# Attention in a hybrid transformer layer: turned probabilities and V held once as plain 32-bit instead of as two rounded parts

### What is the reference?

```python
def softmax_attend(q, k, v):
    s = jnp.einsum('bqhd,bkhd->bhqk', q, k).astype(jnp.float32) * (MLA_QK_DIM ** -0.5)
    probs = jax.nn.softmax(s, axis=-1).astype(v.dtype)
    return jnp.einsum('bhqk,bkhd->bqhd', probs, v)
```

### What was edited?

V is held once as v_f (plain F32); even tiles are copied by ScalarE and odd tiles by VectorE. The turned probabilities are held once as p_t; VectorE copies columns 0 to 511 and ScalarE columns 512 to 1279. The value product is one plain 32-bit product per tile. Semaphore p_high tells of ScalarE's half.

```diff
-        v_parts = put("v_parts", [P, 2, TILES, BANK], F32R, at=kb(72))
-        v_hi, v_lo = v_parts[:, 0], v_parts[:, 1]
+        v_f = put("v_f", [P, TILES, BANK], F32, at=kb(92))
...
-        p_hi = [put(f"p_hi{i}", [P, TOK], F32R, at=kb((120, 141)[i])) for i in range(2)]
-        p_lo = [put(f"p_lo{i}", [P, TOK], F32R, at=kb((125, 146)[i])) for i in range(2)]
+        p_t = [put(f"p_t{i}", [P, TOK], F32, at=kb((120, 146)[i])) for i in range(2)]
...
                 pe.wait_ge(wide_free[g], n)
+                kind, i = wide_names[2 * (n - 1) + g]
+                if kind == "t":
+                    pe.wait_ge(p_high, i + 1)
...
                 for t in range(TILES):
-                    k = slice(t * P, (t + 1) * P)
-
-                    both = acc[:, 0:2 * VD].rearrange("p (a v) -> p a v", v=VD)
-                    pe.matmul(both, p_hi[h % 2][:, k], v_parts[:, :, t, x], start=t == 0, stop=False)
-                    last = pe.matmul(acc[:, 0:VD], p_lo[h % 2][:, k], v_hi[:, t, x], start=False, stop=t == TILES - 1)
+                    if t == BANK // P:
+                        pe.wait_ge(p_high, h + 1)
+                    last = pe.matmul(acc[:, 0:VD], p_t[h % 2][:, t * P:(t + 1) * P], v_f[:, t, x], start=t == 0,
+                                     stop=t == TILES - 1)
...
             def V(t):
-                src = full(act, ("V", t))
-                copy(v_hi[:, t], src).then_inc(v_hi_s, 1)
+                if t % 2 == 0:
+                    src = full(act, ("V", t))
+                    copy(v_f[:, t], src).then_inc(b_free(("V", t)), 1)
...
             def t_(h):
-                src = wide_done(act, ("t", h))[:, 0:TOK]
+                src = wide_done(act, ("t", h))[:, BANK:TOK]
                 if h >= 2:
                     full(act, ("pv", h - 2))
-                copy(p_hi[h % 2][:, :], src).then_inc(p_hi_s, 1)
+                copy(p_t[h % 2][:, BANK:], src).then_inc(p_high, 1)
...
             def V(t):
-                src = full(dve, ("V", t))
-                dve.wait_ge(v_hi_s, t + 1)
-                minus(v_lo[:, t], src, v_hi[:, t]).then_inc(b_free(("V", t)), 1)
+                if t % 2:
+                    src = full(dve, ("V", t))
+                    dve.tensor_copy(v_f[:, t], src).then_inc(b_free(("V", t)), 1)
...
             def t_(h):
-                src = wide_done(dve, ("t", h))[:, 0:TOK]
-                dve.wait_ge(p_hi_s, h + 1)
-                minus(p_lo[h % 2][:, :], src, p_hi[h % 2][:, :]).then_inc(w_free(("t", h)), 1)
+                src = wide_done(dve, ("t", h))[:, 0:BANK]
+                if h >= 2:
+                    full(dve, ("pv", h - 2))
+                dve.tensor_copy(p_t[h % 2][:, 0:BANK], src).then_inc(w_free(("t", h)), 1)
...
-                link(dve, "dve", dve.tensor_scalar(mix[:, x], src[:, 0:VD], stat("sum", h), None, ALU.mult))
-                dve.scalar_tensor_tensor(out=mix[:, x], in0=src[:, VD:2 * VD], scalar=stat("sum", h), in1=mix[:, x],
-                                         op0=ALU.mult, op1=ALU.add).then_inc(b_free(("pv", h)), 1)
+                dve.tensor_scalar(mix[:, x], src[:, 0:VD], stat("sum", h), None, ALU.mult)\
+                    .then_inc(b_free(("pv", h)), 1)
```

More of the change, by code:

```diff
@@ L1554, in build @@
                 turn((kind, i, 1), 7)
-        wide, wide_turns = 0, {}
+        wide, wide_turns, wide_names = 0, {}, []
         for kind, i in STEPS:
@@ L1559, in build @@
                 wide_turns[kind, i] = (wide % 2, wide // 2)
+                wide_names.append((kind, i))
                 wide += 1
@@ L1630, in build @@
                              "wkv_lo_s", "qn_hi_s", "qn_lo_s"))
-        q_raw, q_hi_s, q_lo_s, rot_hi, rot_lo, v_hi_s, k_hi_s, k_lo_s, s_max, p_hi_s, m_hi_s, m_lo_s = (
-            sem(n) for n in ("q_raw", "q_hi_s", "q_lo_s", "rot_hi", "rot_lo", "v_hi_s", "k_hi_s", "k_lo_s", "s_max",
-                             "p_hi_s", "m_hi_s", "m_lo_s"))
+        q_raw, q_hi_s, q_lo_s, rot_hi, rot_lo, k_hi_s, k_lo_s, s_max, p_high, m_hi_s, m_lo_s = (
+            sem(n) for n in ("q_raw", "q_hi_s", "q_lo_s", "rot_hi", "rot_lo", "k_hi_s", "k_lo_s", "s_max",
+                             "p_high", "m_hi_s", "m_lo_s"))
         wo_in, wo_hi_s, wo_lo_s, wo_mm = (sem(f"wo_{n}") for n in ("in", "hi", "lo", "mm"))
```

### What did one profiled run look like?

The page is one execution under the profiler, slowest core; times in us unless marked ns, Lnnn a source line. Parts: engine busy times, 40 slices in busy tenths (PEclk is TensorE's granted clock), DMA queues, the critical chain, the costliest instruction groups (busy, mean ns, idle before and its releaser), DMA issues. The chain is left out here.

```text
span 1372.8 us, 17428 instructions; the slowest of 8 cores (1361.3 to 1372.8 us)
## 1 busy us (share of the span) xinstructions
PE 1274.8 (93%) x6452; PEld 1059.2 (77%) x6452; DVE 942.0 (69%) x1382; ACT 564.2 (41%) x864; POOL 251.5 (18%) x360
## 2 busy tenths in 40 slices
PE   7799799999999999999999999999899987886996
PEld 2378688878888888888888887996787876785885
DVE  2867688778798798797565758877723437456884
ACT  3463222222322322323654543645623345446673
POOL 0034333334434333442000200000021010000000
PEclk9899999999999999999999999999999978876998
DMA  8534766676675676665997755765300000327791
GB/s 269 170 85 112 211 216 213 215 212 198 219 241 180 215 241 175 214 215 184 299 284 235 238 172 166 241 213 167 101 9 0 16 0 1 123 93 276 260 353 46
DMA packets 93366, 242.94 MB, mean 177 GB/s; under 512 B 11361, under 2 KB 25057, under 8 KB 90337
## 3 DMA queue, kind: packets, MB, share of 16 engines
q1 hardware_dynamic: 85538, 218.75, 49.7%
q0 software_dynamic: 7744, 23.08, 5.8%
HBM read 203.77 MB, written 38.01 MB: 176 GB/s over the span
## 5 line engine op out<-in xcount | busy, mean ns | idle before, releaser
L61 PE MATMUL bank<-b_hi,s_hi 128*128 128x512 f32 x624 | 248.9, 399 | 10.6 <-DVE s_lo L730 6.7
L62 PE MATMUL bank<-b_lo,s_hi 128*128 128x512 f32 x624 | 244.5, 392 | 0.0
L63 PE MATMUL bank<-b_hi,s_lo 128*128 128x512 f32 x624 | 243.6, 390 | 0.0
L61 PEld LDWEIGHTS bank<-b_hi,s_hi 128*128 128x128 f32 x624 | 118.0, 189 | 37.1 <-DVE s_lo L730 7.6
L63 PEld LDWEIGHTS bank<-b_hi,s_lo 128*128 128x128 f32 x624 | 117.9, 189 | 24.9
L62 PEld LDWEIGHTS bank<-b_lo,s_hi 128*128 128x128 f32 x624 | 118.1, 189 | 24.2 <-issue 1.7
L369 DVE CUSTOM_DVE_ANT_0 ada_w<-ada_w,cond_context 128x1024 f32<-128x1024 f32 x80 | 98.1, 1227 | 44.1 <-DMA ada_w<-in_w_ada 43.8
L61 PE MATMUL bank<-yu_hi,yw_hi 128*128 128x512 f32 x308 | 120.5, 391 | 4.2 <-DVE yw_lo L1283 2.2
L63 PE MATMUL bank<-yu_hi,yw_lo 128*128 128x512 f32 x308 | 119.9, 389 | 0.0
L62 PE MATMUL bank<-yu_lo,yw_hi 128*128 128x512 f32 x308 | 119.9, 389 | 0.0
L61 PE MATMUL bank<-bc_hi,s_hi 128*128 128x256 f32 x352 | 101.5, 288 | 13.2 <-DVE v L1012 8.8
(11 more groups left out here) (361 smaller groups left out, 2972.1 us busy)
## 6 DMA issues: line engine op xcount, KB each, us to landing
ada_w<-in_w_ada SPq DMA_DIRECT2D x80, 512.0 KB, 4.5
w_raw<-in_f_in SPq DMA_DIRECT2D x44, 512.0 KB, 6.3
g_raw<-in_f_in SPq DMA_DIRECT2D x11, 2048.0 KB, 14.7
yu_raw<-u_op SPq DMA_DIRECT2D x77, 256.0 KB, 4.5
w2s<-in_f_out POOLq DMA_DIRECT2D x88, 128.0 KB, 4.0
w_s<-w2s POOLq DMA_DIRECT2D x44, 256.0 KB, 4.0
u_op<-v SPq DMA_DIRECT2D x44, 256.0 KB, 5.1
yw_raw<-w_s SPq DMA_DIRECT2D x44, 256.0 KB, 3.7
```

The lines of the kernel that those rows point to most:

```text
L61: pe.matmul(acc, w[0], x[0], start=start, stop=False)
L62: pe.matmul(acc, w[0], x[1], start=False, stop=False)
L63: return pe.matmul(acc, w[1], x[0], start=False, stop=stop)
```

### What were the times without the change?

| | before |
|---|---|
| time, median of 3 runs | 1374.18 us (1372.58 to 1374.79) |
| span of the profiled execution, slowest core | 1372.8 us |
| TensorE busy | 1274.8 us (93%) |
| VectorE busy | 942.0 us (69%) |
| ScalarE busy | 564.2 us (41%) |
| value products (L2009, L2010), busy | 22.0 and 20.6 us, 80 of each |
| p_hi copy on ScalarE, one (8 in all) | 1.25 us |
| p_lo subtraction on VectorE, one (8 in all) | 1.49 us |
| granted clock of TensorE, 1180 to 1195 us / 1195 to 1210 us | 0.95 / 0.61 |

### What happened to the run time?

Run time went down by 0.71%.

The changed kernel takes 1364.93 us (median of 4 runs, 1363.76 to 1365.89) against 1374.49 us for the kernel before, measured beside it: a ratio of 0.9929 with a 95% interval of 0.9912 to 0.9947, 9.6 us faster. In some executions of every kernel the cores of one die show a lower granted clock and take some per cent longer; the ratios leave such executions out, and the means over all executions further down leave such cores out.

A forecast was written before the change was run, and what follows sets the result against it. TensorE was taken to set the attention stage's time, its own work unchanged, while idling for ScalarE and VectorE; shorter waits of 2.0 + 0.8 + 0.8 + 1.1 + 0.9 = 5.6 us gave 1368.5 us, range 1361.5 to 1373.0.

The forecast's parts named there:

- shorter evictions gain time: Attention stage: V tiles and probabilities copied by halves, not copied then subtracted, free banks sooner; 0.85 chance of faster.
- The single waits: TensorE's waits in the attention stage, forecast to shorten by 2.0, 0.8, 0.8, 1.1 and 0.9 us.
- the gated-attention output: TensorE waits 3.6 us for the evicted V ahead of it; 2.0 us were to go with ScalarE's copy alone.
- the state product: Attention stage: the same shortening of the eviction was to give 0.8 us ahead of this product.
- the maximum of head 1: Attention stage: the same shortening of the eviction was to give about 0.8 us ahead of it.
- The maximum of head 4: Held back by the 1.49 us subtraction of head 2's probabilities; a half copy gives about 1.1 us of the rows wait.
- the gap of 0.6 us: End of the value products: head 7 was to wait no longer for its subtraction, 0.6 us.
- the waits sum up to 5.6 us: Attention stage gains added as 2.0 + 0.8 + 0.8 + 1.1 + 0.9 = 5.6 us.
- one small operation less: At the end of the value products one small operation of 0.3 us was to go.
- a plain 64-column product costs what the pair did: Value products: if weight load is the floor, 0.22 us, like the 128- and 64-column split products; about 2.2 us a head.
- The clock as the unpriced remainder: Time may go further down if fewer idle stretches keep the clock high; no size given.
- The other side: Plain product costs 0.27 us, 4 us over 80 tiles, and clock stays low 10 us longer: 1378 us; slower 0.07.

### Why was the prediction right, and where its sum was short?

The main cause of the 9.6 us: TensorE ran at its full clock for more of the attention stage. From the first product that makes the keys to the first product of the output projection, as a mean of eight cores, this stage fell from 105.7 to 95.1 us. Of these 10.6 us about 3.5 are idle time that ended (TensorE's waits there add up to 21.1 us before and 17.6 us after), and about 6.5 are the clock: the time at 1.2 GHz fell from 37.5 to 20.7 us, and one such microsecond costs 0.38 us over the 64 core traces of the eight kernels of this study. The other 0.6 us are not accounted for.

- **That shorter evictions gain time: right.** The forecast was 1368.5 us, 5.6 us gained, range 1361.5 to 1373.0; it was 1364.9. With the evictions halved and the fp32r products kept, the stage was 99.2 us, 6.5 us shorter than before, and the mean span of a core over all executions 6.7 us shorter (1357.2 against 1363.9). That the forecast came within 4 us of the measurement is in part luck: the waits gave 2.1 us less than its sum, and the clock, which the sum held at nothing, gave 6.5 us.
- **The single waits: mostly right.** I expected 2.0 of the 3.6 us ahead of the gated-attention output to go; 1.9 went. I expected 0.8 us ahead of the state product; the wait of 0.8 us is gone. I expected 0.8 us ahead of the maximum of head 1; TensorE's wait for that head's exponentials fell by 0.7 us (1.48 to 0.78). The maximum of head 4 no longer waits for VectorE's work on head 2, and TensorE's longest wait for the rows fell from 2.4 to 1.4 us, where I had 1.1. Heads 6 and 7 run without the gap of 0.6 us that stood between them.
- **That the waits sum up to 5.6 us: too much.** The net was 3.5 us, since two waits grew: by 1.1 us for VectorE's gated output, right behind the place where 1.9 us had ended, and by 1.0 us at the end, where the last head's scaling now stands behind 2.36 us of subtractions for the output weights on VectorE. I had booked 0.3 us of gain there, for one small operation less.
- **That a plain 64-column product costs what the pair did, 0.22 us: right, and the wrong conclusion drawn.** Ten tiles take 2.25 us, as before (2.26). The Trainium skill ("TensorE: Matmul & The Clock Gate", LDWEIGHTS) puts a weight load at its number of columns divided by 1.2, in ns. For 128 columns that gives an estimate of 107 ns; here two such instructions start about 0.11 us apart at the full clock, close to it. The step that failed is the one behind it: I booked the plain product at 0 us since its spacing did not change. With the plain product put alone into the kernel before, the stage became 2.7 us shorter, and the mean span of a core over all executions 3.4 us shorter (1360.5 against 1363.9); put on top of halved evictions, it took 4.1 us off the stage (99.2 to 95.1) and 2.6 us off the span, at nearly the same waits (18.1 and 17.8 us).
- **What the form of the product does.** In the fp32r form it is shown to be the columns. With fp32r products of 256 and 256 columns in place of 128 and 64, just as many, in the same order and with nearly the same waits, the time at the low clock in the stage fell from 31.9 to 5.8 us, the stage from 99.2 to 90.8 us, and the kernel's ratio to the kernel before from 0.9968 to 0.9900. That kernel multiplies 2.7 times as many columns for the values and is the fastest of the study (it adds up products that attention does not want, so its output is another one). For the plain form it is an inference: a plain instruction of 256 columns takes 0.215 us where an fp32r product takes 0.115, so a plain 64-column tile of two instructions does about the work of 256 fp32r columns, and with 128 and 128 fp32r columns the stage took 96.1 us with 21.4 us at the low clock, close to the plain form's 95.1 and 20.7.
- **The clock as the unpriced remainder: named, not counted.** I wrote that the time may go further down if fewer idle stretches keep the clock high, and left it out of the sum. It was the larger part, and fewer idle stretches were the smaller part of its cause: with the evictions halved and the fp32r products kept, time at the low clock fell by 5.6 us (37.5 to 31.9), and with the plain products on top by another 11.2. For the probabilities the clock dominates: with their copy and subtraction alone chained again, the stage was 7.1 us longer and had 14.1 us more of low clock, where I had counted 1.7 us of waits; over all executions the mean span of a core was 6.0 us longer.
- **The other side (1378 us by a dearer product and a lower clock)** did not come: the product was not dearer, and the clock moved the other way.

### What carries over to other kernels?

Where TensorE's granted clock drops in a stage (here to a mean of 0.81), price two things for every change: the idle time it ends, and the low-clock time that goes or comes with it; in this kernel the second (6.5 us) was nearly twice the first (3.5 us). Products whose spacing does not depend on their column count are not neutral: here a pair of narrow ones took 0.22 us and a pair of wide ones 0.24, and yet the kernel with the narrow ones was the slower by 8.4 us of the stage, through the clock. And compare a stage by its own landmarks on all cores, since the cores of the changed kernel differed by up to 10 us in the stage (89.4 to 99.6 us) though they run the same program.

### What did the runs show of the hardware?

- The spacing of the value products hardly depends on their columns: a pair took 0.22 us with 128 + 64 fp32r columns, 0.24 us with 256 + 256, and the two instructions of one plain 64-column product 0.22 us, all at the full clock.
- With nearly unchanged waits and as many instructions, TensorE's mean granted clock from the first value product to the turning of the mixed heads was 0.79 (128 + 64 columns, 63.04 us) and 1.00 (256 + 256 columns, 53.72 us). The longest wait in this stretch was 1.9 us in the first and 2.1 us in the second, and TensorE's busy share by the profile 86% and 83%, so neither tells them apart.
- One program on eight cores spread from 5.0 to 29.8 us of low-clock time in the stage (changed kernel), while with 256 + 256 columns the stretch of the value products was 53.6 to 53.7 us on all of them. Why a core falls on the one or the other side within one program was not tried, and what it is about the columns that keeps the clock up stays open.
